# Two-layer attention, convolution and mixture-of-experts encoder: convolution channels side by side, norms by token tile in the stage before, router logits with the router weights stationary

### What does this kernel compute?

```python
# x (1, 256, 1024) f32; D = 1024, 64 experts of width 256, top 8, depthwise width 31
for l in range(2):
    h = rms_norm(x, norm1_w[l]) * (1 + sc1) + sh1
    mix = attention_mixer(h, ...) if l == 0 else conformer_conv(h, ...)
    x = x + g1 * mix
    h = rms_norm(x, norm2_w[l]) * (1 + sc2) + sh2
    x = x + g2 * moe_ffn(h, router_w[l], ...)
# conformer_conv
    a = h @ pw1_w + pw1_b
    g = a[..., :D] * sigmoid(a[..., D:])
    y = depthwise(g, dw_w, width=31) + dw_b
    y = silu(layer_norm(y, ln_w, ln_b))
    return y @ pw2_w + pw2_b
# moe_ffn
    scores = sigmoid(h @ router_w)             # (256, 64), then grouped top 8 of 64
    shared = (silu(h @ ws_gate) * (h @ ws_up)) @ ws_down
```

### What does the change do?

1. The norms ahead of both expert stages and of the convolution move into the stage before, and go by token tile: squares by halves of 512 columns as X is added, mean, 1/rms and scaling of one tile at a time, and the eight transposes of one tile after the other. The attention's norm stays as it was.
2. Router weights and the shared expert's weights are loaded at the end of the stage before.
3. Router logits: the router weights (64 columns) are stationary and hT moves; even and odd channel groups go to the two halves of the partitions of one bank. VectorE copies that, and two matmuls by token tile against a folded identity add the halves and turn them to tokens on partitions.
4. The convolution's chunk m is the channels 128m to 128m+127. Its weights' columns are contiguous; its biases, taps and layer-norm vectors come in as 36 rows (five loads, ahead of the rest of the first weights) and are transposed on TensorE at the stage's start.

```diff
+        def square_half(act, s, t, h):
+            cols = slice(512 * h, 512 * h + 512)
+            act.activation(XN[:, t, cols], X[:, t, cols], ACT.Square, scale=D ** -0.5,
+                           accum_out=half_ss[h][:, t:t + 1]).then_inc(s["squared"][0], 1)
+        def row_mean(dve, s, t):
+            wait_norm(dve, s, "squared", 2 * t + 2)
+            dve.scalar_tensor_tensor(ms[:, t:t + 1], half_ss[0][:, t:t + 1], EPS, half_ss[1][:, t:t + 1],
+                                     ALU.add, ALU.add).then_inc(s["mean"][0], 1)
+        def row_rstd(pool, s):
+            for t in range(TT):
+                wait_norm(pool, s, "mean", t + 1)
+                pool.tensor_tensor(rstd[:, t:t + 1], ms[:, t:t + 1], eps_half[:, t:t + 1], ALU.pow
+                                   ).then_inc(s["rstd"][0], 1)
+        def scale_row(dve, s, t):
+            wait_norm(dve, s, "rstd", t + 1)
+            dve.tensor_scalar(XN[:, t, :], X[:, t, :], rstd[:, t:t + 1], None, ALU.mult).then_inc(s["xn"][0], 1)
+        def turn_rows(pe, s, first_bank):
+            for t in range(TT):
+                wait_norm(pe, s, "xn", t + 1)
+                for k in range(KC):
+                    last = pe.transpose(banks[first_bank + k // 2][:, (k % 2) * T + t * P:(k % 2) * T + (t + 1) * P],
+                                        XN[:, t, k::KC], ident)
+                    if t == 1 and k % 2:
+                        last.then_inc(s["turned"][0], 1)
...
         # attention, end of VectorE's program (the convolution's end is alike)
                         for h in range(2):
...
-                            dve.tensor_tensor(X[:, t, cols], X[:, t, cols], tmp, ALU.add)
+                            dve.tensor_tensor(X[:, t, cols], X[:, t, cols], tmp, ALU.add).then_inc(x_added, 1)
...
+                        row_mean(dve, nx, t)
+                        scale_row(dve, nx, t)
+                    modulate_dve(dve, nx, 0, 1, first_bank=4)
...
         # experts of layer 0, end: ScalarE, VectorE, TensorE
+                    if nx:
+                        for t in range(TT):
+                            for h in range(2):
+                                act.wait_ge(x_done[t], h + 1)
+                                square_half(act, nx, t, h)
+                        modulate_act(act, nx, 1, 0)
...
+                    if nx:
+                        for t in range(TT):
+                            row_mean(dve, nx, t)
+                        for t in range(TT):
+                            scale_row(dve, nx, t)
+                        modulate_dve(dve, nx, 1, 0)
...
+                    if nx:
+                        pe.wait_ge(gated, 4)
+                        turn_rows(pe, nx, 0)
...
         # experts, start: VectorE, TensorE
+                    own.link(dve.tensor_tensor(fold, ident[:, 0:E_N], ident[:, E_N:2 * E_N], ALU.add))
+                    dve.wait_ge(halves_done, 1)
+                    dve.tensor_copy(halves, banks[5][:, 0:T]).then_inc(halves_kept, 1)
...
-                    for t in range(TT):
-                        for k in range(KC):
-                            last = pe.matmul(banks[4][:, t * E_N:(t + 1) * E_N], hT[:, k, t * P:(t + 1) * P],
-                                             RW[:, k, :], start=(k == 0), stop=(k == KC - 1))
-                    last.then_inc(logits_done, 1)
+                    for k in range(KC // 2):
+                        for a in range(2):
+                            last = pe.matmul(banks[5][E_N * a:E_N * (a + 1), 0:T], RW[:, 2 * k + a, :],
+                                             hT[:, 2 * k + a, :], start=(k == 0), stop=(k == KC // 2 - 1))
+                    last.then_inc(halves_done, 1)
                     for g in range(4):
+                        if g == 1:
+                            pe.wait_ge(halves_kept, 1)
+                            for t in range(TT):
+                                last = pe.matmul(banks[4][:, t * E_N:(t + 1) * E_N], halves[:, t * P:(t + 1) * P],
+                                                 fold, start=True, stop=True)
+                            last.then_inc(logits_done, 1)
...
         # convolution: loads at the end of the stage before, TensorE at its start
+                sp.dma_start(conv_rows[0:2, :], pw1_b[0].rearrange("(s n) -> s n", s=2)).then_inc(cvec_in, 16)
+                sp.dma_start(conv_rows[2:2 + CONV_W, :], dw_w[0]).then_inc(cvec_in, 16)
+                for a, src in enumerate((dw_b, conv_ln_w, conv_ln_b)):
+                    sp.dma_start(conv_rows[2 + CONV_W + a:3 + CONV_W + a, :], src).then_inc(cvec_in, 16)
                 sp.dma_start(pw1_low, v[:, PW1_HIGH:KC]).then_inc(pw1_in, 16)
...
+                    for k in range(KC):
+                        last = pe.transpose(banks[7][:, k * CONV_ROWS:(k + 1) * CONV_ROWS],
+                                            conv_rows[:, k * P:(k + 1) * P], ident[0:CONV_ROWS, 0:CONV_ROWS])
+                    last.then_inc(rows_turned, 1)
...
-                                last = pe.matmul(banks[m][:, s * T:(s + 1) * T], PW1(k)[:, s * D + m:(s + 1) * D:KC],
+                                last = pe.matmul(banks[m][:, s * T:(s + 1) * T], PW1(k)[:, s * D + m * P:s * D + (m + 1) * P],
                                                  hT[:, k, :], start=(k == 0), stop=(k == KC - 1))
```

More of the change, by code:

```diff
@@ L151, in pk, with norm, wait_norm @@
             return row.rearrange("(p k) -> p k", k=KC)
-        def norm_sems(tag):
-            return {k: sem(f"{tag}_{k}") for k in
-                    ("squared", "mean", "rstd", "xn", "turned", "h_dve", "h_act")}
+        norm_sem = {k: sem(f"norm_{k}") for k in ("squared", "mean", "rstd", "xn", "turned", "h_dve", "h_act")}
+        def norm(i):
+            later = max(i - 1, 0)
+            before = {"squared": TT * (i > 0) + 2 * TT * later, "mean": (i > 0) + TT * later,
+                      "rstd": (i > 0) + TT * later, "xn": TT * i, "turned": 4 * i, "h_dve": 4 * i, "h_act": 4 * i}
+            return {k: (norm_sem[k], before[k]) for k in norm_sem}
+        def wait_norm(eng, s, key, v):
+            eng.wait_ge(s[key][0], s[key][1] + v)
         XN = W[:, 0:TT * D].rearrange("p (t d) -> p t d", t=TT)
@@ L167, in square_rows, with modulate_act @@
                 act.activation(XN[:, t, :], X[:, t, :], ACT.Square,
-                               accum_out=ss[:, t:t + 1]).then_inc(s["squared"], 1)
-        def modulate_act(act, s, l, which):
+                               accum_out=ss[:, t:t + 1]).then_inc(s["squared"][0], 1)
+        def modulate_act(act, s, l, which, first_bank=0):
             for j in (1, 3):
-                act.wait_ge(s["turned"], j + 1)
+                wait_norm(act, s, "turned", j + 1)
                 for k in (2 * j, 2 * j + 1):
-                    act.activation(hT[:, k, :], banks[j][:, (k % 2) * T:(k % 2 + 1) * T], ACT.Identity,
+                    act.activation(hT[:, k, :], banks[first_bank + j][:, (k % 2) * T:(k % 2 + 1) * T], ACT.Identity,
@@ L175, in modulate_act @@
                                    bias=AB[:, l, which, 1, k:k + 1],
[L176 to L180, removed]
+                                   scale=AB[:, l, which, 0, k:k + 1]).then_inc(s["h_act"][0], 1)
         def norm_pool(pool, s):
-            pool.wait_ge(s["mean"], 1)
-            pool.tensor_tensor(rstd, ms, eps_half[:, 0:2], ALU.pow).then_inc(s["rstd"], 1)
+            wait_norm(pool, s, "mean", 1)
@@ L186, in scale_rows @@
+            pool.tensor_tensor(rstd, ms, eps_half[:, 0:2], ALU.pow).then_inc(s["rstd"][0], 1)
         def scale_rows(dve, s):
-            dve.wait_ge(s["squared"], 2)
-            dve.tensor_scalar(ms, ss, 1.0 / D, EPS, ALU.mult, ALU.add).then_inc(s["mean"], 1)
-            dve.wait_ge(s["rstd"], 1)
+            wait_norm(dve, s, "squared", 2)
+            dve.tensor_scalar(ms, ss, 1.0 / D, EPS, ALU.mult, ALU.add).then_inc(s["mean"][0], 1)
+            wait_norm(dve, s, "rstd", 1)
             for t in range(TT):
@@ L191, in scale_rows, with modulate_dve @@
                 dve.tensor_scalar(XN[:, t, :], X[:, t, :], rstd[:, t:t + 1], None,
-                                  ALU.mult).then_inc(s["xn"], 1)
-        def modulate_dve(dve, s, l, which):
+                                  ALU.mult).then_inc(s["xn"][0], 1)
+        def modulate_dve(dve, s, l, which, first_bank=0):
             for j in (0, 2):
-                dve.wait_ge(s["turned"], j + 1)
+                wait_norm(dve, s, "turned", j + 1)
                 for k in (2 * j, 2 * j + 1):
-                    dve.tensor_scalar(hT[:, k, :], banks[j][:, (k % 2) * T:(k % 2 + 1) * T],
+                    dve.tensor_scalar(hT[:, k, :], banks[first_bank + j][:, (k % 2) * T:(k % 2 + 1) * T],
@@ L199, in modulate_dve @@
                                       AB[:, l, which, 0, k:k + 1], AB[:, l, which, 1, k:k + 1],
[L200 to L204, removed]
+                                      ALU.mult, ALU.add).then_inc(s["h_dve"][0], 1)
```

(121 more changed lines are left out.)

37 lines of the change are left out of this document (15 added, 22 removed).

### Where does the old version spend its time?

The page is one execution under the profiler, slowest core; times in us unless marked ns, Lnnn a source line. Parts: engine busy times, 40 slices in busy tenths (PEclk is TensorE's granted clock), DMA queues, the critical chain, the costliest instruction groups (busy, mean ns, idle before and its releaser), DMA issues. The chain is left out here.

```text
span 1472.7 us, 18719 instructions
## 1 busy us (share of the span) xinstructions
PE 1400.7 (95%) x6812; PEld 744.9 (51%) x6812; DVE 544.2 (37%) x1238; ACT 278.8 (19%) x543; POOL 33.3 (2%) x41
## 2 busy tenths in 40 slices
PE   4989979999999999999969997999999999999996
PEld 1445455454544545445449964645454444545443
DVE  1367253233232332323334982422223232332323
ACT  1026220111111111111112451111111111111111
POOL 3020000000000000000010000000000000000000
PEclk9999989999999999999979998899999999999998
DMA  9979864999999999999981317489999999999991
GB/s 359 358 247 325 339 243 175 380 421 421 422 422 422 422 422 422 422 422 422 424 319 44 158 72 271 186 346 394 420 419 410 412 412 421 402 421 408 416 409 47
DMA packets 88160, 510.94 MB, mean 347 GB/s; under 512 B 23736, under 2 KB 25831, under 8 KB 29359
## 3 DMA queue, kind: packets, MB, share of 16 engines
q1 hardware_dynamic: 84191, 507.81, 85.2%
q10 hardware_dynamic: 3552, 2.24, 0.5%
q0 software_dynamic: 368, 0.25, 0.1%
HBM read 507.20 MB, written 3.06 MB: 346 GB/s over the span
## 5 line engine op out<-in xcount | busy, mean ns | idle before, releaser
L1571 PE MATMUL bank<-ring,W 128*64 128x512 f32 x1088 | 239.4, 592 | 1.8 <-issue 1.0
L1609 PE MATMUL bank<-ring,W 128*64 128x512 f32 x1056 | 241.1, 598 | 0.0
L1571 PE MATMUL bank<-ring,hT 128*64 128x512 f32 x1024 | 225.2, 592 | 0.0
L1405 DVE SCALAR_TENSOR_TENSOR split<-bank,W,split 128x512 fp32r<-128x512 f32 x132 | 99.1, 751 | 190.1 <-ACT split L1233 185.5
L1451 PE MATMUL bank<-pick,split 128*128 128x256 f32 x1120 | 166.7, 292 | 0.0
L1379 DVE TENSOR_TENSOR W<-W,bank 128x256 f32<-128x256 f32 x66 | 40.9, 620 | 336.5 <-ACT W L1223 336.5
L1571 PEld LDWEIGHTS bank<-ring,W 128*64 128x64 f32 x1088 | 79.5, 137 | 155.4 <-issue 155.4
L1571 PEld LDWEIGHTS bank<-ring,hT 128*64 128x64 f32 x1024 | 73.6, 137 | 146.2 <-issue 146.2
L1550 PE MATMUL bank<-split,pickT 128*128 128x512 f32 x528 | 140.6, 408 | 3.3 <-DVE split L1405 3.3
L1451 PEld LDWEIGHTS bank<-pick,split 128*128 128x128 f32 x1120 | 142.3, 190 | 1.0 <-issue 1.0
L1233 ACT ACTIVATE split<-bank,W 128x512 fp32r<-128x512 f32 x132 | 90.7, 687 | 244.3 <-PE bank L1609 244.3
(11 more groups left out here) (252 smaller groups left out, 1053.4 us busy)
## 6 DMA issues: line engine op xcount, KB each, us to landing
ring<-in_exp_w_gate SPq DMA_DIRECT2D x132, 1024.0 KB, 10.9
ring<-in_exp_w_up SPq DMA_DIRECT2D x132, 1024.0 KB, 13.0
ring<-in_exp_w_down SPq DMA_DIRECT2D x132, 1024.0 KB, 11.2
ring<-in_ada_w SPq DMA_DIRECT2D x40, 1024.0 KB, 7.6
W<-in_ada_w SPq DMA_DIRECT2D x8, 1024.0 KB, 16.3
ring<-in_pw_w SPq DMA_DIRECT2D x4, 2048.0 KB, 12.6
ring<-in_w_in SPq DMA_DIRECT2D x4, 1952.0 KB, 12.0
ring<-in_w_out SPq DMA_DIRECT2D x1, 4096.0 KB, 16.4
```

The costliest lines, as they stand in the source:

```text
L1405: dve.scalar_tensor_tensor(O_lo[:, cols], banks[6 + h][:, :], gslot[:, 0:1], O_hi[:, cols].bitcast(F32), ALU.mult, ALU.subtract).then_inc( ...
L1571: last = pe.matmul(banks[4][64 * b:64 * b + 64, :], xgT[v][:, k, c0:c0 + 64], gu(slot(2 * u + b), k), start=(k == 0), stop=(k == KC - 1))
L1609: last = pe.matmul(banks[6 + h][64 * b:64 * b + 64, :], UT[:, j, 64 * b:64 * b + 64], down(slot(2 * u + b), j, h), start=(j == 0), stop=(j ...
```

### How long did it take before?

| | |
|---|---|
| time, median of 3 runs (range) | 1472.3 us (1471.29 to 1472.4) |
| profiled execution, own time / span in the trace | 1474.55 us / 1472.7 us |
| granted TensorE clock, mean | 0.976 |
| busy: TensorE, VectorE, ScalarE | 1400.7, 544.2, 278.8 us |
| first product of the convolution (L1858), starts of its 256 TensorE instructions | 768.6 to 831.2 us |
| taps on VectorE (L1817), 169 | 67.5 us busy |
| TensorE waiting for scaled rows (L210 for L191), 3 times | 20.6 us, longest 7.8 us |

### Did it help?

Faster: a run takes 0.58% less time than it did.

The changed kernel takes 1463.51 us, the median of 4 runs (1461.92 to 1464.64); the kernel before took 1471.8 us beside it (4 runs, 1469.77 to 1472.4). The ratio is 0.9942, with a 95% interval of 0.9927 to 0.9957: 6.3 to 10.7 us less, about 8.5 us. The forecast was 1457 us, 15.5 us less. The profiled execution took 1463.54 us, its span in the trace 1461.4 us.

What follows compares the result with a forecast made beforehand. TensorE was taken to bound the expert stages, and VectorE's taps the convolution once three chunks exist. Expert stages 12.5, product's start 0.6 and first chunks 2.4 sum to 15.5 us less: 1457 us, range 1451 to 1463.

Steps and rivals of the forecast that it cites:

- The borders: Norm behind the last addition into X: 3.4 us less at the attention's end, 3.5 us less at the convolution's end.
- The logits: Router logits ahead of the expert stages: 2.5 to 4 us instead of 7.06 and 5.23, so 3 and 2.6 us less.
- The product's start: Convolution's first product, against the kernel before: starts at 768.0 instead of 768.63 us, counted as 0.6 us gained.
- My worst case: Row loads ahead of the convolution's weights hold the queue: product about 50 us late, near 1507 us; chance of slower 0.04.
- The first three chunks: Convolution's product before the taps: 96 instructions every 0.22 instead of 0.244 us with contiguous weights, 2.4 us less.
- The rest of the product's gain hides behind VectorE: Convolution after three chunks: VectorE's taps set the pace, so faster product instructions there bring nothing more to the total.
- The sum: Whole kernel: 12.5 + 0.6 + 2.4 = 15.5 us less, so 1457 us; chance of faster 0.90.

### Why was the prediction right in its direction and wrong in size?

**Main cause of the measured outcome.** The kernel became faster because the entries into the two expert stages became shorter: with only the norms by tile, the early loads and the new logits it took 1459.2 us against 1471.85 us (ratio 0.9917, interval 0.9898 to 0.9936: 9.4 to 15.0 us less). The third part, the convolution's channels side by side, took some of that back: with it the time was 1463.5 us (0.9942, interval 0.9927 to 0.9957, which overlaps the other a little). In the traces the convolution, from the end of the experts before it to its last product, lasted 125.4 us before, 122.0 us without that part and 129.0 us with it.

**The borders.** I forecast that the norm behind the last addition into X would shrink by 3.4 us at the attention's end and 3.5 us at the convolution's end. It shrank by 4.0 us (9.7 to 5.7) and 4.2 us (9.8 to 5.6). With the norms and early loads alone the kernel was 4.6 to 9.7 us faster. Mechanism and size hold.

**The logits.** I forecast 2.6 and 3 us; from the logits' start to the shared expert's first product the trace shows 2.4 us (8.4 to 6.1) and 3.4 us (10.3 to 6.9) less. The sizes hold here too. All of these gains passed through the expert loops: the stretch of layer 0's experts was 538.3 us before and 538.5 us after.

**The product's start: this step failed.** I put it 0.6 us earlier; against the end of the experts before it, it came 1.9 us later (15.5 to 17.4 us). A wait of 2.36 us for its own weights stood ahead of it; without that wait it would have come 0.5 us sooner. I had counted engines only and left out the landing of the product's own weights: 7.2 us before, when nothing waited for it, but 13.6 us after, with 36 rows in five loads ahead of them. My worst case had this load in view, but as a queue blocked for 50 us by slow issue; the five issues took under 0.4 us each, and what happened was smaller and elsewhere. The packets show the rows following one another, and one sixteenth of the weights starting only 8.8 us after the first row. A second trace with the rows ahead, that of the kernel with nine added matmuls further on, has the same wait, 2.6 us. With the rows issued after the weights, the weights landed in 7.3 us and the product waited only for the border.

**The first three chunks: this term was mis-sized by the clock.** I forecast 2.4 us from contiguous weights; 1.0 us came (25.5 to 24.6 us). At a granted clock of 1.00 in both, interleaved channels needed 24.3 us and channels side by side 22.7 us, with the eight transposes of the rows among them, so the forecast's gain is there when the clock is: 1.6 us, and 0.7 us more for the transposes. In the whole change the stretch had 0.89. Why isn't shown: without the wait for the weights it had 1.00 in three other kernels, but 0.94 in the kernel before and 0.92 with the norms and early loads alone. The weight loads themselves, at 1.00, fell from 337 to 190 ns; the elements that they read no longer stand 32 bytes apart. The Trainium skill, "SBUF — State Buffer", section "Door 1: The DMA port swizzle", says that every access that moves on to a new 16-byte line pays a penalty; these numbers agree.

**"The rest of the product's gain hides behind VectorE": this step failed too.** The rest was not free. TensorE, done sooner, stood 4.46 us for VectorE's last taps (0.60 us before), and then formed the layer norm's means at 0.50, that is 1.2 GHz: ten instructions in 4.64 us instead of 2.42. On the path to the end that cost 2.7 us (84.4 to 87.1 us from the first tap to the last product). With nine needless matmuls in that wait the clock was 1.00, the means took 2.43 us and the stretch 84.40 us again. A saving off the critical path moved the wait to a place where it costs the clock.

**The sum.** Forecast: 12.5 us at the expert stages and 3.0 us at the convolution. Traces: 13.9 us at the entries of the expert stages and -3.6 us at the convolution. Of the 6.6 us missing there, 2.5 us are the product's start, 1.4 us the first three chunks and 2.7 us the stretch behind them. A further 1.0 us was lost in the two expert stages behind their entries (0.2 and 0.8 us), in this one execution. That makes 9.3 us, inside the 6.3 to 10.7 us that the timed runs give. With the two causes mended together (the rows issued after the weights, and the nine needless matmuls) the kernel took 1458.1 us, against 1472.9 us for the kernel before beside it (ratio 0.9897, interval 0.9872 to 0.9923: 11 to 19 us less), near the 15.5 us that I had forecast for the change as it was. That is no confirmation: it took two repairs of which the forecast knew nothing.

**What stays open.** The matmuls that keep TensorE busy lowered the median by 5.4 us, while the trace gives them 2.7 us; the intervals of these ratios reach 2 to 4 us either way, and I don't know how much of the rest is real.

### What carries over to other kernels?

When a border between stages gets shorter, look up the landing of the weights behind it, not only the engines: a load that nobody waited for may become the next wait, and a handful of small rows ahead of it can delay one engine's share of the whole load. When an engine off the critical path gets faster, look at what it does after its longer wait: if the work behind the wait is on the path, it may run at the lower clock, and the saving turns into a loss. Put a part that reorders data to the test alone, apart from the parts that shorten the path; here it cost about 4 us, by medians whose intervals overlap a little, inside a change that gained 8.5 us.

### What did the runs show of the hardware that I had not expected?

36 rows of 4 KB, 147 KB in all, delayed the landing of 2 MB behind them by 6.4 us (7.2 to 13.6 us), since all but the first two rows, and behind them one sixteenth of the weights' packets, passed one at a time. A wait of 4.46 us of TensorE was followed by work at 0.50 of the full clock; with the wait cut to 0.58 us it ran at 1.00, and ten instructions took 2.43 instead of 4.64 us (a second trace with a wait of 4.46 us had 4.11 us). Logits with 64-column weights on two halves of the partitions: sixteen instructions of 256 columns took 3.68 us at both borders, where thirty-two of 64 columns took 5.23 and 7.06 us; the granted clock was 0.50 in all of these but the 5.23 us, where it was 0.70.
